# A fp32 two-layer decoder trunk: long products read their 512 weight columns as two interleaved halves

## The diff under test

The moving operand of every product with streamed weights goes through `halves`: the matmul reads column 0, then 256, then 1, then 257 and so on. The bank in PSUM is still written in sequence, so it holds the columns interleaved. Each instruction that takes such a bank out reads it with a stride of two columns (`in_order`) and writes two contiguous halves (`by_halves`), which restores the order; other operands are viewed the same way. Loads, the conversion to `w_hi` and `w_lo`, and the matmuls of the attention parts are as before.

```diff
@@ -166,8 +166,15 @@
         gated = [junk[:, i * 512:(i + 1) * 512].rearrange("p (g t) -> p g t", t=T) for i in (1, 2)]
         lng_b, lnb_b = gpost[:, 0:A_W], gpost[:, A_W:D]
 
+        def in_order(bank):
+
+            return bank.rearrange("p (c h) -> p h c", h=2)
+
+        def by_halves(cols):
+            return cols.rearrange("p (h c) -> p h c", h=2)
+
         def bank2(b):
-            return ps[:, 2 * b:2 * b + 2, :]
+            return ps[:, 2 * b:2 * b + 2, :].rearrange("p b (c h) -> p b h c", h=2)
...
-                        last = nc.scalar.activation(relu_tok[:, b, :], ps[:, 2 * (j % 2) + b, :], ACT.Relu,
+                        last = nc.scalar.activation(by_halves(relu_tok[:, b, :]), in_order(ps[:, 2 * (j % 2) + b, :]), ACT.Relu,
...
-                        last = nc.vector.tensor_scalar(dst[:, b, :], ps[:, 2 * ((u + i) % 2) + b, :], rst[:, 6 + b:7 + b], factor,
+                        last = nc.vector.tensor_scalar(by_halves(dst[:, b, :]), in_order(ps[:, 2 * ((u + i) % 2) + b, :]),
+                                                       rst[:, 6 + b:7 + b], factor,
                                                        ALU.mult, *(() if factor is None else (ALU.mult,)))
...
-                        ins = nc.vector.tensor_tensor(y_sb[:, b, cols], ps[:, 2 * OUT_BUF[c] + b, :], gpost[:, cols],
-                                                      ALU.mult)
+                        ins = nc.vector.tensor_tensor(by_halves(y_sb[:, b, cols]), in_order(ps[:, 2 * OUT_BUF[c] + b, :]),
+                                                      by_halves(gpost[:, cols]), ALU.mult)
...
-                    ys = y_sb[:, :, j * NC:(j + 1) * NC]
+                    ys = y_sb[:, :, j * NC:(j + 1) * NC].rearrange("p b (h c) -> p b h c", h=2)
                     nc.vector.tensor_tensor(ys, ys, bank2(j % 2), ALU.add).then_inc(post_done, 1)
...
-                    nc.vector.tensor_tensor(total[b], y_sb[:, b, j * NC:(j + 1) * NC], ps[:, 2 * (j % 2) + b, :],
-                                            ALU.add).then_inc(s_ysum, 1)
+                    nc.vector.tensor_tensor(by_halves(total[b]), by_halves(y_sb[:, b, j * NC:(j + 1) * NC]),
+                                            in_order(ps[:, 2 * (j % 2) + b, :]), ALU.add).then_inc(s_ysum, 1)
...
-                    source = total[b] if j < 3 else ps[:, HELD + b, :]
-                    return nc.vector.tensor_tensor(y_sb[:, b, cols], source, gpost[:, cols], ALU.mult)
+                    source = by_halves(total[b]) if j < 3 else in_order(ps[:, HELD + b, :])
+                    return nc.vector.tensor_tensor(by_halves(y_sb[:, b, cols]), source, by_halves(gpost[:, cols]), ALU.mult)
...
@@ -1202,6 +1210,13 @@
             def mm(dst, lhsT, rhs, start, stop):
                 return nc.tensor.matmul(dst, lhsT, rhs, start=start, stop=stop, skip_group_check=True)
 
+            def halves(cols):
+
+                return cols.rearrange("p (h c) -> p c h", h=2)
+
+            def mm_w(dst, lhsT, w, start, stop):
+                return mm(dst, lhsT, halves(w), start, stop)
+
             def tick_tokens(buf, s, slot, hi, lo, ready, hi_done=(), opens=True):
 
...
-                            mm(dst, hi[:, kt, tok], w_hi[:, slot, i, :], opens and kt == 0, False)
-                        mm(dst, hi[:, kt, tok], w_lo[:, slot, i, :], False, False)
-                        last = mm(dst, lo[:, kt, tok], w_hi[:, slot, i, :], False, kt == KT - 1)
+                            mm_w(dst, hi[:, kt, tok], w_hi[:, slot, i, :], opens and kt == 0, False)
+                        mm_w(dst, hi[:, kt, tok], w_lo[:, slot, i, :], False, False)
+                        last = mm_w(dst, lo[:, kt, tok], w_hi[:, slot, i, :], False, kt == KT - 1)
                 last.then_inc(pe_ticks, 1)
...
```

More of the change, by code:

```diff
@@ L665, in gelu_v @@
                 for b in range(TB):
-                    last = nc.scalar.activation(va_n[:, b, j * NC:(j + 1) * NC], ps[:, 2 * j + b, :], ACT.Gelu,
+                    last = nc.scalar.activation(by_halves(va_n[:, b, j * NC:(j + 1) * NC]), in_order(ps[:, 2 * j + b, :]), ACT.Gelu,
                                                 scale=rst[:, 6 + b:7 + b])
@@ L672, in gelu_u @@
                 for b in range(TB):
-                    last = nc.scalar.activation((q_flat, k_flat)[j][:, b, :], ps[:, 2 * j + b, :], ACT.Gelu,
+                    last = nc.scalar.activation(by_halves((q_flat, k_flat)[j][:, b, :]), in_order(ps[:, 2 * j + b, :]), ACT.Gelu,
                                                 scale=rst[:, 6 + b:7 + b])
@@ L1014, in take @@
                         cols = slice(3 * NC, 4 * NC)
-                        nc.vector.tensor_tensor(y_sb[:, b, cols], ps[:, b, :], gpost[:, cols], ALU.mult
-                                                ).then_inc(s_yl, 1)
+                        nc.vector.tensor_tensor(by_halves(y_sb[:, b, cols]), in_order(ps[:, b, :]), by_halves(gpost[:, cols]),
+                                                ALU.mult).then_inc(s_yl, 1)
                         dve.wait_ge(s_yl, 2 * k - 1 + b)
@@ L1231, in closing_ticks @@
                             dst, tok, slot = ps[:, 2 * buf + b, :], slice(b * P, (b + 1) * P), s % RING
-                            mm(dst, hid_hi[:, kt, tok], w_hi[:, slot, i, :], False, False)
-                            mm(dst, hid_hi[:, kt, tok], w_lo[:, slot, i, :], False, False)
-                            last = mm(dst, hid_lo[:, kt, tok], w_hi[:, slot, i, :], False, kt == KT - 1)
+                            mm_w(dst, hid_hi[:, kt, tok], w_hi[:, slot, i, :], False, False)
+                            mm_w(dst, hid_hi[:, kt, tok], w_lo[:, slot, i, :], False, False)
+                            last = mm_w(dst, hid_lo[:, kt, tok], w_hi[:, slot, i, :], False, kt == KT - 1)
                         if b == 1:
@@ L1243, in products @@
                     for b in range(TB):
-                        last = mm(ps[:, b, :], act[:, 2 * s + i, b * P:(b + 1) * P], w[:, s, i, :],
+                        last = mm_w(ps[:, b, :], act[:, 2 * s + i, b * P:(b + 1) * P], w[:, s, i, :],
                                   s == 0 and i == 0 and act is act_hi and w is w_hi, False)
@@ L1307, in opening_ticks @@
                     for i in range(2):
-                        mm(ps[:, 2 * buf + 1, :], act_hi[:, 2 * s + i, P:T], w_hi[:, s, i, :], s == 0 and i == 0, False)
+                        mm_w(ps[:, 2 * buf + 1, :], act_hi[:, 2 * s + i, P:T], w_hi[:, s, i, :], s == 0 and i == 0, False)
                 pe.wait_ge(lo_ready, 8 * u + 1)
@@ L1311, in opening_ticks @@
                 for i in range(2):
-                    mm(ps[:, 2 * buf + 1, :], act_hi[:, i, P:T], w_lo[:, 0, i, :], False, False)
-                    last = mm(ps[:, 2 * buf + 1, :], act_lo[:, i, P:T], w_hi[:, 0, i, :], False, False)
+                    mm_w(ps[:, 2 * buf + 1, :], act_hi[:, i, P:T], w_lo[:, 0, i, :], False, False)
+                    last = mm_w(ps[:, 2 * buf + 1, :], act_lo[:, i, P:T], w_hi[:, 0, i, :], False, False)
                 last.then_inc(pe_ticks, 1)
@@ L1317, in opening_ticks @@
                     for b in range(TB):
-                        mm(ps[:, 2 * buf + b, :], act_hi[:, 2 + i, b * P:(b + 1) * P], w_lo[:, 1, i, :], False, False)
+                        mm_w(ps[:, 2 * buf + b, :], act_hi[:, 2 + i, b * P:(b + 1) * P], w_lo[:, 1, i, :], False, False)
                 late_transposes(k, 1)
@@ L1322, in opening_ticks @@
                     for b in range(TB):
-                        last = mm(ps[:, 2 * buf + b, :], act_lo[:, 2 + i, b * P:(b + 1) * P], w_hi[:, 1, i, :], False, False)
+                        last = mm_w(ps[:, 2 * buf + b, :], act_lo[:, 2 + i, b * P:(b + 1) * P], w_hi[:, 1, i, :], False, False)
                 last.then_inc(pe_ticks, 1)
@@ L1362, in block0_hi @@
                     for i in range(2):
-                        mm(ps[:, 0, :], act_hi[:, 2 * s + i, 0:P], w_hi[:, s, i, :], s == 0 and i == 0, False)
+                        mm_w(ps[:, 0, :], act_hi[:, 2 * s + i, 0:P], w_hi[:, s, i, :], s == 0 and i == 0, False)
                 pe.wait_ge(post_done, u - 1)
@@ L1396, in block0_lo @@
                 for i in range(2):
-                    mm(ps[:, 0, :], act[:, i, 0:P], w[:, 0, i, :], False, False)
+                    mm_w(ps[:, 0, :], act[:, i, 0:P], w[:, 0, i, :], False, False)
             def late_transposes(k, s):
```

## The computation

```python
for layer in range(DEPTH):                      # 2 layers
    h = rmsnorm(x, norm_pre_mix[layer])
    if layer % 2 == 0:
        y = gmlp_dilated_layer(h, ab_w_in, ..., ab_w_out)     # 2048 -> 5120, 2048 -> 2048
    else:
        y = stick_breaking_layer(h, sb_w_in, sb_w_out)        # 2048 -> 6144, 2048 -> 2048
    x = x + rmsnorm(y, norm_post_mix[layer])
    h = rmsnorm(x, norm_pre_ffn[layer])
    y = jnp.square(jax.nn.relu(h @ w1)) @ w2                  # 2048 -> 8192 -> 2048
    x = x + rmsnorm(y, norm_post_ffn[layer])
```

## The kernel as it stood

| | before |
|---|---|
| time, median of 3 runs | 2122.86 us (2122.51 to 2123.09) |
| profiled execution | 2122.69 us, span 2120.7 us |
| TensorE matmul busy | 2111.2 us (100%), x9448 |
| TensorE weight load busy | 1748.5 us (82%) |
| VectorE busy | 1481.2 us (70%) |
| ScalarE busy | 1028.1 us (48%) |
| granted TensorE clock | 0.999 |
| HBM read | 403.41 MB, 191 GB/s over the span |

### Its profile

How to read it: one execution, slowest core, us unless ns; L and a number is a source line. 1 busy time by engine, 2 the same in 40 slices (tenths; PEclk the granted TensorE clock), 3 DMA queues, 4 the chain that set the end, 5 groups by cost and what they waited for, 6 DMA issues and landing times.

```text
span 2120.7 us, 25442 instructions
## 1 busy us (share of the span) xinstructions
PE 2111.2 (100%) x9448; PEld 1748.5 (82%) x9448; DVE 1481.2 (70%) x1924; ACT 1028.1 (48%) x1180; POOL 20.1 (1%) x24
## 2 busy tenths in 40 slices
PE   9999999999999999999999999999999999999998
PEld 7888888888888888888888888888888888888886
DVE  6797867764774775586778778577746855764875
ACT  6444346543543453454645554665434544544553
POOL 0000001000000000000000000000000000000000
PEclk9999999999999999999999999999999999999999
DMA  9655555656656656655555555456556566656553
GB/s 323 207 179 171 191 193 170 206 195 187 195 199 190 186 198 218 184 193 198 178 179 178 179 178 199 160 160 216 199 186 192 180 213 182 198 197 214 183 199 119
DMA packets 204077, 406.81 MB, mean 192 GB/s; under 512 B 6544, under 2 KB 9936, under 8 KB 203472
## 3 DMA queue, kind: packets, MB, share of 16 engines
q1 hardware_dynamic: 203712, 405.37, 58.3%
q10 hardware_dynamic: 272, 0.16, 0.0%
HBM read 403.41 MB, written 2.10 MB: 191 GB/s over the span
## 4 chain that ended last, share of the span: by engine, by line
PE 99%; DVE 0%; DVEq 0%; ACT 0%; issue 0%; POOL 0%; POOLq 0%
PE ps L1203 99%; PE ps L1352 1%; DVE x_sb L767 0%; PE ps L1431 0%; DVE act_pair L1111 0%; DVE act_pair L773 0%; ACT tmp L497 0%; DVE y_sb L1081 0%; DVEq L110 0%; DVE w_lo L800 0%; PE ps L1257 0%; POOL rs_bc L350 0%; PE ps L1545 0%; PE ps L1550 0%; DVE rst L856 0%
## 5 line engine op out<-in xcount | busy, mean ns | idle before, releaser
L723 DVE TENSOR_TENSOR w_lo<-w_raw,w_hi 128x1024 fp32r<-128x1024 f32 x750 | 910.7, 1225 | 561.9 <-ACT w_hi L394 558.2
L394 ACT ACTIVATE w_hi<-w_raw 128x1024 fp32r<-128x1024 f32 x750 | 789.9, 1061 | 897.0 <-PE ps L1203 893.2
L1203 PE MATMUL ps<-w_hi,act_pair 128*128 128x512 f32 x3456 | 1072.0, 390 | 0.4 <-ACT w_hi L457 0.3
L1203 PEld LDWEIGHTS ps<-w_hi,act_pair 128*128 128x128 f32 x3456 | 647.1, 188 | 136.2 <-issue 2.0
L1203 PE MATMUL ps<-w_lo,act_pair 128*128 128x512 f32 x1728 | 670.2, 390 | 0.0
L1203 PE MATMUL ps<-w_hi,hid_hi 128*128 128x512 f32 x1280 | 498.7, 390 | 0.0
L1203 PE MATMUL ps<-w_hi,hid_lo 128*128 128x512 f32 x1280 | 498.0, 389 | 0.0
L1203 PE MATMUL ps<-w_lo,hid_hi 128*128 128x512 f32 x1280 | 498.0, 389 | 0.0
L1203 PEld LDWEIGHTS ps<-w_lo,act_pair 128*128 128x128 f32 x1728 | 324.1, 188 | 66.6 <-DVE w_lo L800 0.4
L829 DVE STREAM_TRANSPOSE qT<-kT 32x256 f32<-32x256 f32 x608 | 265.0, 436 | 42.2 <-ACT kT L605 32.8
L1203 PEld LDWEIGHTS ps<-w_hi,hid_lo 128*128 128x128 f32 x1280 | 240.2, 188 | 50.0
(11 more groups left out here) (104 smaller groups left out, 474.3 us busy)
## 6 DMA issues: line engine op xcount, KB each, us to landing
w_raw<-in_ffn_w_dram SPq DMA_DIRECT2D x256, 1024.0 KB, 5.3
w_raw<-in_sb_w_in_dram SPq DMA_DIRECT2D x48, 1024.0 KB, 5.1
w_raw<-in_ab_w_in_dram SPq DMA_DIRECT2D x36, 1024.0 KB, 5.2
w_raw<-in_ab_w_out_dram SPq DMA_DIRECT2D x16, 1024.0 KB, 5.0
w_raw<-in_sb_w_out_dram SPq DMA_DIRECT2D x16, 1024.0 KB, 5.0
w_raw<-in_ab_w_in_dram SPq DMA_DIRECT2D x6, 512.0 KB, 8.5
x_sb<-in_x_dram SPq DMA_DIRECT2D x8, 256.0 KB, 7.2
gpost<-in_norm_post_mix_dram SPq DMA_DIRECT2D x2, 1024.0 KB, 7.9
```

The costliest lines, as they stand in the source:

```text
L394: nc.scalar.activation(w_hi[:, t % RING, :, :], w_raw[:, t // 2, h:h + 2, :], ACT.Copy).then_inc(hi_ready, 1)
L723: nc.vector.tensor_tensor(w_lo[:, t % RING, :, :], w_raw[:, t // 2, h:h + 2, :], w_hi[:, t % RING, :, :].bitcast(F32), ALU.subtract).then_ ...
L1203: return nc.tensor.matmul(dst, lhsT, rhs, start=start, stop=stop, skip_group_check=True)
```

## Timing with the edit

Change in run time: -4.3%.

| | before | after |
|---|---|---|
| time, median of 4 runs | 2122.82 us | 2031.8 us (2031.6 to 2031.87) |
| ratio after / before | | 0.9571 (95% interval 0.9555 to 0.9588) |
| profiled span | 2120.7 us | 2029.9 us |
| TensorE matmul busy | 2111.2 us | 2016.0 us |
| TensorE idle in the span | 9.5 us | 13.9 us |

The change makes the kernel 91.0 us faster. The number of instructions is the same, and so is the clock.

What follows compares the result with a forecast made beforehand. The prediction took TensorE to bound the kernel nearly everywhere. It added 1925 us for a slower moving read to 2123 us, giving 4048 us, with a range of 2000 to 4060 us.

Steps and rivals of the forecast that it cites:

- What bounds the kernel: TensorE nearly everywhere, busy 2111 of 2121 us; 9024 products of 512 columns at 226.7 ns make 2046 us.
- The rate of the new read: In each streamed-weight product, the moving read supplies a column only every second cycle: +213.3 ns each, +1925 us in all.
- The page that was cited: Skill page on SBUF, cachelines note: each access crossing to a new 16-byte line pays a penalty; no run showed it yet.
- The other side: In the streamed products, 13.4 ns each are a sequential-read stall that alternating hides; about 2002 us; faster had chance 0.33.
- The strided evictions: Reordering evictions from PSUM, 0.6 to 1.2 us each, hardly reach the end; the last, if doubled, adds about 1 us.

Runs made afterwards that it cites:

- the kernel with products of 64 tokens: Kernel before, contiguous read kept, but nearly all hi x lo and lo x hi products load only 64 of a block's 128 tokens as stationary operand; 2146.41 us.

## Afterwards

### Why the prediction was wrong

The main cause of the result: the order in which a product reads its 512 four-byte weight columns sets its time, and read contiguously they did not keep up with TensorE. Each product took 226.7 ns from start to start, while 512 columns at 2.4 GHz (granted clock 0.999) need 213.3 ns. Reading two places in turns, one column from each alternately, brought this to 215.9 ns, and 9024 x 10.8 ns = 97.5 us. With only the order of the read changed, and the instructions that take results out of PSUM left as they were (results stay interleaved), the kernel took 2032.71 us, against 2122.7 us for the kernel before and 2031.8 us for the whole change. Why the contiguous read is held up is not shown, only that blocks of 16 bytes matter to it.

- **What bounds the kernel: right.** The prediction said that TensorE's stream of products sets the time nearly everywhere, with 9024 products at 226.7 ns. An estimated saving of 97.5 us there became 90.8 us of the span.
- **The rate of the new read: wrong, and this is the step that failed.** The prediction took it that a read whose next column lies 1,024 bytes away supplies a column only every second cycle, +213.3 ns per product and 4048 us in all. No row stood behind that rate. Measured: -10.8 ns, and 2031.8 us. It priced the jump from one column to the next; what the read in turns has, and a plain jump has not, is that it comes back to each block of 16 bytes on every second column, four times in all. About such a slow rate exists for reads that move on without coming back: in a sweep over every second column and then the others the product took 451 ns (4144.81 us), and in four sweeps over every fourth 461 ns (4236.6 us).
- **The page that was cited.** The Trainium skill, page "SBUF — State Buffer", in its cachelines note, says that crossing to a new 16-byte line costs, and that two hits per line suffice for full speed. SBUF is the on-chip memory in which the weight tiles `w_hi` and `w_lo` lie. The traces agree that 16 bytes matter: turns between places 8 bytes apart, inside one block of 16 bytes, took 2123.22 us and 226.7 ns, and turns 16 bytes apart 2032.22 us and 215.9 ns. They disagree on the rest, and the measurement decides. Crossing at every column in turns gave the fastest time of all (215.9 ns); two columns per line in a sweep ran at half the pace (451 ns); four per line, the contiguous read, still took 10.8 ns more than the turns.
- **The other side: right in kind, too large.** The prediction gave a faster kernel a chance of 0.33. Its way there was that the 13.4 ns over 213.3 are a stall of the contiguous read, which alternating hides, giving 2002 us. The term was mis-sized: 10.8 of the 13.4 ns went, which accounts for 23 us (9024 x 2.6 ns), and 6.7 us were given back elsewhere. 2002 + 23 + 7 = 2032 us. The range of 2000 to 4060 us holds the measured time only because it reached down to this case; the mechanism of the sum was another. For the floor, the Trainium skill, page "TensorE: Matmul & The Clock Gate", section "Wait — 56ns, not 53.3ns?", states 215.7 ns from start to start for 512 columns at the full clock; the trace after the change agrees, with 215.9 ns. Set beside the 226.7 ns of before, the page's figure leaves 11 ns per product that neither the column count nor the clock explains.
- **What was given back: not foreseen.** TensorE idled 13.9 us instead of 9.5. Before the products of layer 1's attention sums, where it had not idled at all, it now idled 2.4 us in total, and it waited 1.6 us for the weights' low parts from VectorE.
- **The strided evictions: right.** Taking results out of PSUM with a stride was to cost next to nothing. One such instruction of 512 columns on ScalarE took 675 ns instead of 676, one on VectorE 744 as before.
- **Two rivals of the cause.** A fixed cost of the weight load is ruled out: with each of 256 columns read twice running, full weight loads beside 512 columns, the product took 215.9 ns and the kernel 2031.79 us. A collision of the load with the contiguous read is not excluded by that, but making most weight loads shorter (134 instead of 188 ns) gave 229.5 ns per product and 2146.41 us, no gain. Traffic of VectorE and of the DMA engines is ruled out by the kernel before itself: in stretches of 40 us TensorE got through 178 or 179 matmuls whether VectorE was busy for 18.0 or 33.9 us, and with a DMA share of 0.26 as with 0.62.

### What to carry to other kernels

Divide a long piece of TensorE's chain by its number of matmuls and set it beside columns over granted clock. Here it stood 6% above that (226.7 against 213.3 ns), at full clock and without waits, and most of the excess was the moving read; in another kernel, a read in another order tests it. With 4-byte moving operands, reading two places in turns, 16, 64 or 1,024 bytes apart, won back 4.8% per product (226.7 to 215.9 ns) here, and with the places 1,024 bytes apart the evictions put the columns back at no cost; sweeps over every second column doubled the time instead. No run here has operands of another width. A prediction for an access pattern that the trace does not contain should say how often each small block of memory is come back to, and not only how far the next element lies.

### What the runs showed of the hardware

All at granted clock 0.999, 512 four-byte columns per product, start to start from the chain:

| order of the read | columns in a row within one 16-byte block | ns per product | kernel, us |
|---|---|---|---|
| contiguous (the kernel before) | 4 | 226.7 | 2122.82 |
| 0, 2, 1, 3 in each block of 4 | 4 | 226.7 | 2123.22 |
| each of 256 columns twice running | 8 | 215.9 | 2031.79 |
| turns, 16 bytes apart | 1, each block four times | 215.9 | 2032.22 |
| turns, 64 bytes apart | 1, each block four times | 215.9 | 2033.14 |
| turns, 1,024 bytes apart | 1, each block four times | 215.9 | 2032.71 |
| evens, then odds | 2 | 451.1 | 4144.81 |
| every other pair | 2 | 451.1 | 4144.71 |
| every fourth column | 1 | 461.3 | 4236.6 |

One reading fits all nine rows, but only the times are shown, not the mechanism. Its figures are estimates from these rows. Take the 2.6 ns by which the fastest orders stay over 213.3 ns as a fixed part of every product. To move on to a new block of 16 bytes then takes at least about 1.75 ns ((226.7 - 2.6) / 128 blocks = 1.75; (451.1 - 2.6) / 256 = 1.75), and two blocks that are wanted by neighbouring columns are fetched together ((461.3 - 2.6) / 256 pairs of blocks = 1.79). The contiguous read wants a block every 1.667 ns (213.3 / 128) and falls behind by 0.084 ns, 128 times, which is the 10.8 ns; the turns want two blocks in every 3.33 ns and never do. Open are the source of the 2.6 ns, and the 2.8 ns that the kernel with products of 64 tokens took more per product.
